# A two-layer hybrid decoder trunk on eight cores: 28 of the 32 halves of layer 1's output projection moved into the last head pair's attention steps

## The diff under test

Row block k (of 16) of the output projection needs the attention output of all head pairs, and in the last pair query block j is done after its last step; so halves 4j to 4j+3 can be computed from then on. The change lists 28 steps of the last pair (4 to 27 and 31 to 34) in which TensorE also computes one half, through bank 7. ScalarE squares and sums that half one step later, and VectorE multiplies it by the norm's weights into a float32 buffer in SBUF (5 buffers of a row block, in space of the first operand buffers). One and two steps after the second half of a block has been squared, GpSimd makes the inverse root (at the first half), multiplies the copied half by it in place, and adds it to the residual. The last two row blocks are made after the pair as before, in banks 0 to 3.

```diff
+OUT_IN_LOOP = 28
+OUT_STEP = [4 + u for u in range(24)] + [31 + u for u in range(4)]
+def out_unit(g, after):
+    i = g - 7 * NS - after
+    return OUT_STEP.index(i) if i in OUT_STEP else None
+def finishes(g):
+    found = []
+    for k in range(OUT_IN_LOOP // 2):
+        for half in range(2):
+            if g - 7 * NS == OUT_STEP[2 * k + 1] + 2 + half:
+                found.append((k, half))
+    return found
...
+        ybuf = [arena_t[:, y_mark + D * i:y_mark + D * i + D] for i in range(5)]
...
@@ GpSimd
+            def finish(k, half):
+                n = NB + k
+                if half == 0:
+                    inverse_rms_out(n)
+                po.wait_ge(s_ors, n + 1)
+                po.wait_ge(s_oe, 2 * n + half + 1)
+                po.wait_ge(d_hr[k], 16)
+                hs = hr1[k][:, half * 512:(half + 1) * 512]
+                ys = ybuf[k % 5][:, half * 512:(half + 1) * 512]
+                e.tensor_scalar(out=ys, in0=ys, scalar1=ors[:, n:n + 1], scalar2=None, op0=ALU.mult).then_inc(s_ysc, 1)
+                po.wait_ge(s_ysc, 2 * k + half + 1)
+                e.tensor_tensor(out=hs, in0=hs, in1=ys, op=ALU.add).then_inc(s_hadd, 1)
             for g in range(8 * NS):
                 pair_sum(g)
...
+                for k, half in finishes(g):
+                    finish(k, half)
...
-            for b in range(1, NB):
+            for b in range(OUT_IN_LOOP // 2 + 1, NB):
@@ TensorE
+            def output1(u, bk):
+                b, half = u // 2, u % 2
+                for c in range(8):
+                    m = e.matmul(out=bank(bk), lhsT=mixT1[:, c, b * 128:b * 128 + 128],
+                                 rhs=wout1[:, c, half * 512:(half + 1) * 512], start=c == 0, stop=c == 7)
+                m.then_inc(s_op, 1)
...
                     project(c + 1, k, hf, 7)
+                u = out_unit(g, 0)
+                if u is not None:
+                    pe.wait_ge(d_wout1, 16)
+                    pe.wait_ge(s_mix, 56 + u // 4 + 1)
+                    pe.wait_ge(s_oe, 2 * NB + u)
+                    output1(u, 7)
             weighted(8 * NS - 1)
...
+            pe.wait_ge(s_mix, 64)
+            pe.wait_ge(s_e, 8 * NS)
+            for u in range(OUT_IN_LOOP, 32):
+                output1(u, u % 4)
@@ ScalarE
             for g in range(8 * NS):
                 logs(g)
+                if out_unit(g, 1) is not None:
+                    u = out_unit(g, 1)
+                    out_square(NB + u // 2, u % 2, 7, junk1)
                 if g + 2 < 8 * NS:
                     expo(g + 2)
                 expo_sums(g)
...
-            for n in range(NB, NB + 16):
-                u = 2 * (n - NB) % 6
+            for n in range(NB + OUT_IN_LOOP // 2, NB + 16):
+                u = 2 * (n - NB) % 4
...
@@ VectorE
+            def out_evict(u):
+                k, half = u // 2, u % 2
+                dv.wait_ge(s_osq, 2 * NB + u + 1)
+                dv.wait_ge(d_rows, 32)
+                if k < 5:
+                    dv.wait_ge(s_o, values_before(7 * NS))
+                    dv.wait_ge(s_gate, 32)
+                else:
+                    dv.wait_ge(s_hadd, 2 * NB + 2 * (k - 5) + half + 1)
+                e.tensor_tensor(out=ybuf[k % 5][:, half * 512:(half + 1) * 512], in0=bank(7), in1=rows[:, half * 512:(half + 1) * 512],
+                                op=ALU.mult).then_inc(s_oe, 1)
...
                 if g + 2 < 8 * NS:
                     product(g + 2)
+                if out_unit(g, 1) is not None:
+                    out_evict(out_unit(g, 1))
                 weights(g)
```

## The program it belongs to

```python
def stick_breaking_attention(q, k, v):
    ...
        log_beta = jax.nn.log_sigmoid(z)
        log_1m = jnp.where(valid, jax.nn.log_sigmoid(-z), 0.0)
        after = lax.cumsum(log_1m, axis=3, reverse=True) - log_1m
        a = jnp.where(valid, jnp.exp(log_beta + after), 0.0)
        outs.append(jnp.einsum('bhqk,bkhd->bqhd', a.astype(v.dtype), vp[:, :kend]))
    ...

def stick_breaking_mixer(h, w_in, w_out):
    q, k, v, g = _split(h @ w_in, SB_SPLITS)
    ...
    return (o.reshape(b, l, SB_WIDTH) * jax.nn.silu(g)) @ w_out

        # in reference(), odd layer:
            y = stick_breaking_mixer(rms_norm(h, sb_pre_norm[i]), sb_w_in[i], sb_w_out[i])
            h = h + rms_norm(y, sb_post_norm[i])
```

## Where the time went without the edit

| stretch of the slowest core | us | PE busy | DVE busy | ACT busy | POOL busy | granted clock |
|---|---|---|---|---|---|---|
| whole span | 1352.9 | 83% | 68% | 68% | 44% | 0.945 |
| 1120 to 1210, a pair with projections | 90 | 80.13 | 81.66 | 78.74 | 50.83 | 0.98 |
| 1210 to 1291, last pair and the first projection halves | 81 | 65.09 | 67.38 | 67.94 | 42.38 | 0.80 |
| 1291 to 1345, output projection | 54 | 53.53 | 21.14 | 23.18 | 36.01 | 0.99 |
| 1345 to 1353, the end | 8 | 0.00 | 1.41 | 1.15 | 3.92 | 0.81 |

### One profiled run, no edit

How to read it: one execution, slowest core, us unless ns; L and a number is a source line. 1 busy time by engine, 2 the same in 40 slices (tenths; PEclk the granted TensorE clock), 3 DMA queues, 4 the chain that set the end, 5 groups by cost and what they waited for, 6 DMA issues and landing times.

```text
span 1352.9 us, 27144 instructions; the slowest of 8 cores (1342.6 to 1352.9 us)
## 1 busy us (share of the span) xinstructions
PE 1120.9 (83%) x8496; PEld 503.6 (37%) x8496; DVE 924.5 (68%) x1212; ACT 920.6 (68%) x1487; POOL 590.1 (44%) x556
## 2 busy tenths in 40 slices
PE   2677967987887666889888998999899889987797
PEld 1333432333434334334334343343343433432243
DVE  2444364355364324489998998998999989989833
ACT  2767353364354422588898888988988989889833
POOL 2000252062051402365565555655655655556556
PEclk9899998998989878799999999999999999989799
DMA  9961630440340651520020020200200200050023
GB/s 200 182 120 48 140 115 32 95 134 6 70 144 11 203 97 47 125 32 1 2 33 1 2 33 1 33 1 2 33 1 2 33 1 1 2 175 13 1 94 156
DMA packets 58233, 82.02 MB, mean 61 GB/s; under 512 B 15568, under 2 KB 44496, under 8 KB 58096
## 3 DMA queue, kind: packets, MB, share of 16 engines
q1 hardware_dynamic: 40640, 61.06, 15.3%
q0 software_dynamic: 17456, 19.24, 9.7%
HBM read 70.04 MB, written 20.45 MB: 67 GB/s over the span
## 4 chain that ended last, share of the span: by engine, by line
PE 37%; ACT 19%; DVE 16%; issue 14%; POOL 5%; DMA 5%; SPq 2%; ACTq 1%; DVEq 0%; POOLq 0%
PE ps L670 6%; DVE arena L1416 6%; PE ps L839 6%; PE ps L832 5%; ACT ps L1172 4%; ACT arena L1157 4%; DMA arena<-w 4%; ACT arena L1166 3%; PE ps L926 3%; PE ps L938 3%; SPq L467 2%; PE ps L915 2%; POOL arena L645 2%; PE ps L892 2%; DVE arena L1278 2%
## 5 line engine op out<-in xcount | busy, mean ns | idle before, releaser
L625 POOL TENSOR_TENSOR arena<-arena 128x512 f32<-128x512 f32 (+1 forms) x296 | 372.7, 1259 | 320.5 <-DVE arena L1406 245.3
L1416 DVE TENSOR_TENSOR arena<-arena,ps 128x1024 bf16<-128x1024 f32 (+1 forms) x296 | 355.5, 1201 | 17.1 <-ACT ps L1172 14.1
L1157 ACT ACTIVATE arena<-ps 128x1024 f32<-128x1024 f32 x288 | 292.4, 1015 | 0.7 <-PE ps L898 0.7
L1406 DVE SCALAR_TENSOR_TENSOR arena<-arena 128x512 f32<-128x512 f32 (+1 forms) x296 | 229.7, 776 | 39.6 <-ACT arena L1157 34.5
L1172 ACT ACTIVATE ps<-ps 128x512 f32<-128x512 f32 (+1 forms) x296 | 170.8, 577 | 81.5 <-PE ps L915 45.8
L839 PE MATMUL ps<-arena 128*128 128x512 bf16 (+1 forms) x832 | 202.8, 370 | 11.9 <-DMA arena<-w 10.1
L670 PE MATMUL ps<-arena 128*128 128x512 bf16 (+3 forms) x840 | 171.6, 351 | 26.9 <-DVE arena L1269 7.9
L1166 ACT ACTIVATE arena<-arena 128x512 bf16<-128x512 f32 x288 | 178.9, 621 | 0.5 <-POOL arena L625 0.4
L938 PE MATMUL ps<-arena 128*64 128x256 bf16 x1152 | 133.8, 292 | 25.5 <-DVE arena L1416 17.2
L915 PE MATMUL ps<-arena 128*128 128x512 bf16 x288 | 113.1, 393 | 22.5 <-ACT arena L1166 22.2
L1213 DVE SCALAR_TENSOR_TENSOR arena<-ps,arena 128x512 f32<-128x512 f32 x66 | 46.5, 746 | 120.0 <-POOL arena L553 80.9
(11 more groups left out here) (131 smaller groups left out, 1391.5 us busy)
## 6 DMA issues: line engine op xcount, KB each, us to landing
arena<-x SPq DMA_DIRECT2D x32, 512.0 KB, 5.2
arena<-w POOLq DMA_DIRECT2D x13, 1024.0 KB, 15.9
hd<-arena SPq DMA_DIRECT2D x17, 512.0 KB, 2.9
arena<-hd SPq DMA_DIRECT2D x16, 512.0 KB, 10.1
out<-arena SPq DMA_DIRECT2D x16, 512.0 KB, 2.7
arena<-arena SPq DMA_DIRECT2D x32, 135.0 KB, 4.0
arena<-wout POOLq DMA_DIRECT2D x2, 2048.0 KB, 28.8
x1d<-arena SPq DMA_DIRECT2D x12, 256.0 KB, 2.9
```

The source lines that it names most:

```text
L625: e.tensor_tensor(out=sx[g % 2][0:p, :, 0:w], in0=e_sb[g % 4][0:p, :, 0, 0:w], in1=e_sb[g % 4][0:p, :, 1, 0:w], op=ALU.add).then_inc(s_s, 1)
L1157: e.activation(out=e_sb[g % 4], in_=zs.rearrange('p (s r q) -> p s r q', s=2, r=2), func=AF.Exp).then_inc(s_e, 1)
L1406: e.scalar_tensor_tensor(out=eb[0:p, :, 1, 0:w], in0=eb[0:p, :, 0, 0:w], scalar=1.0, in1=eb[0:p, :, 1, 0:w], op0=ALU.add, op1=ALU.mult).th ...
L1416: e.tensor_tensor(out=out, in0=e_sb[g % 4][0:p, :, :, 0:w], in1=X.unsqueeze(2).to_broadcast([p, 2, 2, w]), op=ALU.mult).then_inc(s_a, 1)
```

## On the chip

The edit cost 5.3% of the run time.

The changed kernel took 1429.79 us, the median of 5 executions (1422.48 to 1473.76), beside 1354.21 us for the kernel before: a ratio of 1.0529, 95% interval 1.0503 to 1.0555, slower. The profiled execution spans 1424.8 us on its slowest core, core 4, which is also the slowest core in the trace of before.

What follows compares the result with a forecast made beforehand. A serial loop through bank 7 (matmuls, square, exponential, product, copy) was to set the 28 steps: 1357 - 48 (tail) + 90 (loop) + 5 (clock) - 4 (edges) = about 1400 us, range 1379 to 1426.

Steps and rivals of the forecast that it cites:

- The tail, forecast at 48 us less: Projection after the last pair, set by TensorE: 28 halves at 1.73 us leave it, 48 us less.
- The loop, forecast at 5.35 us a step: 28 last-pair steps: matmuls, square, exponential, product, copy in series through bank 7, 5.35 us in place of 2.12, +90 us.
- 0.60 + 0.19: ScalarE's square of a half, as a link of the serial loop: 0.60 + 0.19 us.
- The clock term: TensorE in the new steps: granted clock about 0.9, each half 0.2 us more, +5 us.
- the forecast change of the pair (+91 us): Last pair: loop +90 us, clock +5 us, steps at the edges with only part of the loop -4 us.
- GpSimd, forecast at some 3.9 us a step: GpSimd in the 28 steps: sum 1.27, add 1.27, scaling 0.5 to 1.3, small work 0.5; fits under the loop.
- The forecast's way to a time that is not slower: Last pair: loop doesn't close, GpSimd sets 3.8 us steps, +47 against -48, about 1356 us; within 2% given 0.09.

Runs made afterwards that it cites:

- the kernel with both orders changed: Changed kernel with VectorE's copy of the half ahead of the product and TensorE's half ahead of the carry matmul: 1394.65 us, ratio 1.0292.

## Review

### Why the prediction was right in its direction and mechanism, and too low in size

**The main cause.** The change moved 28 halves of 8 matmuls from a tail in which TensorE ran through them without a break into 28 attention steps, where each half passes through one PSUM bank and a serial loop of three engines: the half's matmuls, ScalarE's square of it, ScalarE's exponential of the scores of a later step, VectorE's product of that exponential, and VectorE's copy of the half, which frees the bank for the next. In the trace these five follow one another without slack; a turn took 5.2 us at the fast clock and 6.7 us at the slow one, against 2.1 us for a step before. The last head pair grew by 122.4 us, the tail shrank by 48.2 us, and the kernel went from 1354 to 1430 us (ratio 1.0529). With the matmuls alone in the steps, and nobody reading the bank, the ratio was 0.9869; with the copy placed ahead of the product, nothing else changed, it was 1.0299.

**The tail, forecast at 48 us less (28 halves at 1.73 us): right.** It measured 48.2 us less.

**The loop, forecast at 5.35 us a step with fast matmuls: right, though two of its terms were off in opposite directions.** The first turn took 5.2 us, and the waits lie where they were forecast: VectorE's product waited 104 us for the exponential, ScalarE's square 104 us for the matmuls. A half by itself took 1.89 us at the high clock, not the 1.73 us that one takes in an unbroken row of them, and the square held the exponential back by 0.58 us (from 1248.53 to 1249.11 us in one turn), not by 0.60 + 0.19. The Trainium skill says, in "PSUM — Partial Sum Buffer", Engine vs sequencer instructions, that the queues of ScalarE, VectorE and GpSimd are strict FIFO. By that rule a waiting square holds up the exponential behind it, and the trace agrees: the exponential (needed two steps later and ready long before) began as the square ended (at 1249.11 us, the square having waited 4.36 us for the half and run from 1248.53 for 0.60 us).

**The clock term, forecast at +5 us, was the step that failed.** It assumed a granted clock of about 0.9 and 0.2 us more for each half. Over 170 us of the pair the granted clock was 0.78, and a half took 2.80 us on average: the 88.3 us of all 256 matmuls, less 9.9 us for the tail's, over 28. That is 1.07 us more than the 1.73 us at the high clock, 30 us in all in place of 5, and accounts for 25 of the 31 us between the forecast change of the pair (+91 us) and the measured one (+122 us). Of the 30 us some 5 are the half's slower start (28 times 1.89 - 1.73) and 25 the clock. With six useless matmuls added to each of the 28 steps in time that TensorE spent waiting, the clock over 90 us of the pair was 1.00 in place of 0.81, the projection's matmuls took 60.8 us in place of 88.3, and the pair 24.6 us less, though this rests on two executions. The Trainium skill says in "TensorE: Matmul & The Clock Gate", What's actually happening, that "the default state is throttled, and activity releases the throttle"; the run with the added matmuls agrees. The forecast took the clock of the last pair before, 0.80, as if it would improve with more work; it fell to 0.76 over the whole pair. Which of TensorE's waits cost it the clock is not shown: with the copy ahead of the product its wait for the bank fell to 2.5 us and the clock over those 90 us rose to 0.92, yet its wait for ScalarE's logarithm rose from 8.6 to 31.9 us.

**GpSimd, forecast at some 3.9 us a step and under the loop: too low, and under the loop only because the loop was slower still.** Its multiplication of a half by the inverse root was put at 0.5 to 1.3 us and took 1.58 us; where the copy had been placed ahead of the product, with one row block's root, two scalings, two adds and two pair sums GpSimd needed 10.7 us for two steps, 5.35 us each, no less than the loop at the fast clock. Leaving the scaling out of the changed kernel gave 6 us; leaving it out where the loop had been shortened gave 38 us. The forecast's way to a time that is not slower (the loop doesn't close, GpSimd sets steps of 3.8 us, about 1356 us) fell twice: the loop closed, and GpSimd's steps took 5.35 us, at which the kernel measured 1395 us.

**Where the time landed.** The forecast was 1400 us with an upper end of 1426 us. The ratio of 1.0529 to 1354.21 us is 1426 us, at that end; the median of all five executions, 1429.79 us, is just over it. A half of 2.80 us in the sum would have put it near 1425 us.

What is left is 6 us of the 31, and it is the sum of terms of both signs. Two are seen in the trace. VectorE's product, put at 0.71 us, took 0.88 us on average, 0.17 us more in each of 28 turns or about 5 us: four times it took 1.63 to 1.70 us, beside a GpSimd addition. And ScalarE's logarithm waited 5.0 us for GpSimd, in the steps without a half between the 24th and the 25th. Against them stand the other links of the loop, shorter than forecast: a turn at the high clock took 5.2 us with a half of 1.89 us in it. No run separates these terms, and how they add up stays open.

### What to carry to other kernels

Where work is moved into the steps of a pipelined loop through a single buffer, write out the ring that frees the buffer, with everything that stands ahead of each link in its engine's program; its length is the step, however idle the engines are, and one instruction's place in one engine's order was worth 31 us here. Where a ring makes TensorE wait in every turn, price its matmuls at both levels of its clock and let the range span them: a half took 1.89 us in this ring at the high one and up to 3.6 us at the low one, and no run here says beforehand which it gets. And when a ring is found, add up the busiest engine too: here it was a second limit of the same height, and shortening the ring alone won no more than 32 of the 72 us that the ratio of 1.0529 stands for; with GpSimd's multiplication left out as well the ratio was 1.0008.

### What the runs showed of the hardware that was not expected

- GpSimd's multiplication of 128x512 float32 by a value per partition took 1.58 us, its addition of two such tiles 1.27 us: the operation with one tensor input was the dearer. The Trainium skill's "GPSIMD Engine Reference", Engine selection, has an operation with one input at roughly line rate and one with two inputs at about half of VectorE's speed; here the measurement decides, and the one-input form was slower.
- GpSimd's pair sum took 1.72 us in place of 1.27 when VectorE's product, with two tensors from SBUF, ran beside it, and the product itself, which had begun beside GpSimd's addition (L665), 1.19 us in place of 0.69. It shows in the kernel with both orders changed:

```profile
1247.33 1.27 POOL L665 TENSOR_TENSOR arena<-arena 128x512 f32<-128x512 f32 x1
...
1247.95 1.19 DVE L1463 SCALAR_TENSOR_TENSOR arena<-arena 128x512 f32<-128x512 f32 x1 [0.22 <-ACT arena L1209]
1248.56 1.72 POOL L650 TENSOR_TENSOR arena<-arena 128x512 f32<-128x512 f32 x1
```

- Beside GpSimd's addition of a half to the residual, in the changed kernel, the one of the two that started later took 1.70 us, and the other its usual 1.26 or 0.69 us:

```profile
1230.08 1.26 POOL L665 TENSOR_TENSOR arena<-arena 128x512 f32<-128x512 f32 x1
1230.19 1.70 DVE L1461 SCALAR_TENSOR_TENSOR arena<-arena 128x512 f32<-128x512 f32 x1 [4.33 <-ACT arena L1207]
```

```profile
1364.96 0.69 DVE L1461 SCALAR_TENSOR_TENSOR arena<-arena 128x512 f32<-128x512 f32 x1
1365.07 1.70 POOL L665 TENSOR_TENSOR arena<-arena 128x512 f32<-128x512 f32 x1
```

- The same "GPSIMD Engine Reference" says in Key points that GpSimd shares its SBUF interfaces with VectorE and contends with VectorE instructions that take two SBUF inputs; these lines agree.
- Adding 28 x 6 matmuls whose results nobody uses made the kernel faster by some 24 us, by two executions.
